# A decoder layer on eight cores: the second FFN down phase ordered by block, and the mixer's norms and one residual moved into it

## The chip, the cores and the metric

The kernel runs on one Trainium2 chip with 8 cores. Every core runs the same program on its own part of the data: one prompt sequence and 16 of the 128 sample rows. A core has TensorE (PE, matrix products into PSUM), VectorE (DVE), ScalarE (ACT), GpSimd (POOL, which here only issues DMAs) and SyncE (SP, DMAs too). Times are microseconds (us) on the device, of the slowest core; a run's time is a little more than the span from its first to its last instruction.

## The reference

One layer of a decoder: an FFN, a mixer, a second FFN, each between two norms and with a shift, scale and gate from a condition. Cut to what the change touches:

```python
def rms_norm(x, w):
    return x * rsqrt(mean(x * x, axis=-1) + EPS) * w

def layer(x, c, ...):
    h = modulate(rms_norm(x, ln_ffn1_pre), sh1, sc1)
    x = x + 0.5 * g1 * rms_norm(swiglu(h, ffn1_w_gate, ffn1_w_up, ffn1_w_down), ln_ffn1_post)
    h = modulate(rms_norm(x, ln_mix_pre), shm, scm)
    proj = h @ w_in            # u, y, q, f, v, g of the two head groups
    ...                        # RG-LRU and HGRN2
    x = x + gm * rms_norm(mix, ln_mix_post)
    h = modulate(rms_norm(x, ln_ffn2_pre), sh2, sc2)
    x = x + 0.5 * g2 * rms_norm(swiglu(h, ffn2_w_gate, ffn2_w_up, ffn2_w_down), ln_ffn2_post)
```

The prompt has 2048 tokens and D_MODEL 1024 a core; the FFN is 2816 wide (22 chunks of 128, `NJ`). Products are in bf16, residuals and norms in float32.

## The kernel before

**Tiling.** Activations lie transposed: 128 partitions of features, tokens in the free dimension. The prompt is four blocks of 512 tokens, numbered 0 to 3; a block of x is 8 chunks of 128 features. An FFN runs in two halves of two blocks; the first FFN's halves are p = 0 (blocks 0, 1) and p = 1 (blocks 2, 3). Each half has a gate/up phase (22 columns j, for both blocks) and a down phase of 16 groups. A group (dc, bi) is 22 matmuls of 128x512 (L967) that make feature chunk dc of block bi of the half, in one of two PSUM banks. A table says which group comes when: in `PLAIN` the two blocks alternate, so a weight column serves two groups. The second half has `SPLIT`: the first 8 groups alternate, then four groups of the half's first block (block 2), then four of its second (block 3). The last four do not run in the phase: they are deferred into the mixer's start, one after each of a few mixer products.

**What the other engines do there.** After each group ScalarE copies the result to regB (L1119, the evacuation) and squares it (L537). VectorE adds the squares of the chunks up (L559), and TensorE sums the total over the partitions (L566); ScalarE then makes rstd of it with Ln and Exp (L593, L595). The same is done meanwhile for the two blocks that come next (here blocks 0 and 1, whose FFN output has been added to x by then): `sums_of` and `scalar_next_half` set which squares go with which group. When their rstd is there, VectorE scales each chunk (`vector_scaled`, L629) and ScalarE adds the shift and writes it to hT (`scalar_shift`, L607), three chunks a group, or in the mixer's start what is left. TensorE may begin group g when the square of group g-2 is done (L965).

**The mixer.** It runs in steps i = 0 to 18, one per pair of head chunk and block (n = i), software-pipelined: step i makes f, u, v, q, g of n = i and finishes n = i-1. The order on each engine is written out by hand: `tensor_prompt`, `scalar_prompt`, `vector_prompt` and, ahead of them, the entry functions. TensorE opens step i with the products of the state (L1984, `tensor_o`), then v (L1887, 32 small matmuls), the statistics (L1921), q, and so on. VectorE in a step does the scan of the logs (L2432), the convolution (L2529 to L2535), khT and khE (L2441, L2445), qT (L2455); then residual work; mixl (L2578); ktok, the copy of the transposed keys (L2463), for which TensorE's state products (L1962) wait; then the recurrence (L2552 to L2568), on (L2497), the state (L2484, L2490), mix (L2513), scT (L2471), gi, gq (L2542, L2503) and the state again.

**The residual.** The FFN output of blocks 2 and 3 is added to x in the mixer: per chunk a pair on VectorE, L629 (scaled by gate and rstd) and L680 (the addition), called by `vector_ffn_residual`. Block 2 has chunks 0 to 2 in the entry, 3 at the end of step 0, 4 and 5 in step 1, 6 and 7 in step 2; block 3 has one chunk in step 2, three in step 3, four in step 4 (the table `RESIDUAL`).

**Weights.** They lie in HBM as float32 and come as bf16 into a ring of 10 slots (`NR`), issued by POOL in the order of use (`ring_load`, L430), each when the slot's last reader is done. A weight column of the down phase is three loads (8, 8 and 6 chunks of 22).

## Time and profile before

| | |
|---|---|
| median of 3 runs | 1416.4 us (1414.76 to 1416.4) |
| the profiled execution's own time | 1415.41 us |
| its span, slowest of 8 cores | 1414.2 us (cores 1408.1 to 1414.2) |
| PE busy | 1303.5 us, 92% |
| DVE busy | 682.1 us, 48% |
| ACT busy | 633.7 us, 45% |
| down-phase matmuls, L967 | 1056, 231.5 us |
| residual additions in the FFNs, L680 | 48, 0.69 us each |
| ring loads of w_down | 62 of 256 KB and 31 of 192 KB, 5.3 and 5.5 us to landing |

A busy share says how much an engine worked, not whether anybody waited for it. PE is the engine with the most work, and mostly waits for nobody; where it does, the other engines' times count. The second half's gate/up phase ends at about 461 us and its down phase runs from there; the mixer's first product is at 523.4 us.

### The profile page before, as it was taken

How to read it: one execution, taken by the hardware profiler on the slowest of the kernel's cores; microseconds unless marked ns; L12 is line 12 of the kernel's file. 1: busy time of each engine (PE TensorE's matmuls, PEld its weight loads, DVE VectorE, ACT ScalarE, POOL GpSimd, SP SyncE). 2: the span in 40 equal slices, each digit the busy share in tenths (PEclk: the TensorE clock that was granted, in tenths of full speed). 3: DMA queues.
4: the chain of work that ended last, by engine and by line, in shares of the span. 5: the costliest groups of instructions: out<-in, count | busy, mean ns of one | idle time of the engine just before them, and what ended most of it. 6: DMA issues, size and time to landing. Idle time of an engine off the chain costs nothing.

```text
span 1414.2 us, 26141 instructions; the slowest of 8 cores (1408.1 to 1414.2 us)
## 1 busy us (share of the span) xinstructions
PE 1303.5 (92%) x8821; PEld 665.9 (47%) x8821; DVE 682.1 (48%) x1253; ACT 633.7 (45%) x1069; POOL 256.9 (18%) x489
## 2 busy tenths in 40 slices
PE   1799999999999998778998987899999999999997
PEld 0355444444444444334454443344444444444787
DVE  2312112345422247888888888476642345422033
ACT  3311113461121467768988887742223462111122
POOL 2212211112221132111221121111111211121000
PEclk8799999999999999989999998999999999999999
DMA  9978986559997598555786674756975845796112
GB/s 198 150 105 118 177 160 85 70 82 140 141 138 108 75 130 122 74 79 77 100 114 95 94 111 68 101 78 116 201 130 83 122 70 95 161 153 102 27 43 81
DMA packets 91361, 154.63 MB, mean 109 GB/s; under 512 B 10208, under 2 KB 32096, under 8 KB 90080
## 3 DMA queue, kind: packets, MB, share of 16 engines
q0 software_dynamic: 69840, 126.97, 64.2%
q1 hardware_dynamic: 21392, 25.99, 5.9%
q8 instruction: 75, 1.23, 0.3%
q14 instruction: 54, 0.44, 0.1%
HBM read 266.82 MB, written 13.05 MB: 198 GB/s over the span
## 4 chain that ended last, share of the span: by engine, by line
PE 75%; DVE 8%; issue 7%; ACT 6%; DMA 3%; DVEq 0%; ACTq 0%; POOLq 0%
PE pb L896 21%; PE pb L907 21%; PE pb L967 12%; PE pb L789 5%; PE pb L1830 5%; PE pb L1899 3%; DMA ring<-w_ada 3%; DVE tmp L629 2%; PE pb L1887 2%; DVE regC L2490 1%; PE pb L460 1%; DVE regC L2566 1%; ACT regA L607 1%; DVE sg L2422 1%; PE pb L1006 1%
## 5 line engine op out<-in xcount | busy, mean ns | idle before, releaser
L896 PE MATMUL pb<-regA,ring 128*128 128x512 bf16 x1408 | 335.1, 381 | 4.1 <-DVE regA L657 2.7
L907 PE MATMUL pb<-regA,ring 128*128 128x512 bf16 x1408 | 333.6, 380 | 0.3 <-ACT rs L1184 0.3
L1255 DVE TENSOR_TENSOR regC<-sg,pb 128x512 bf16<-128x512 f32 x176 | 120.8, 687 | 390.2 <-PE pb L907 365.1
L1085 ACT ACTIVATE sg<-pb 128x512 f32<-128x512 f32 x176 | 105.0, 597 | 407.2 <-PE pb L896 404.0
L967 PE MATMUL pb<-regC,ring 128*128 128x512 bf16 x1056 | 231.5, 379 | 0.0
L907 PEld LDWEIGHTS pb<-regA,ring 128*128 128x128 bf16 x1408 | 138.0, 98 | 168.1 <-issue 3.2
L896 PEld LDWEIGHTS pb<-regA,ring 128*128 128x128 bf16 x1408 | 131.4, 98 | 153.5 <-issue 8.1
L1830 PE MATMUL pb<-regA,ring 128*128 128x512 bf16 x640 | 157.6, 392 | 2.7 <-ACT sqm L2134 1.4
L967 PEld LDWEIGHTS pb<-regC,ring 128*128 128x128 bf16 x1056 | 102.3, 98 | 121.3
L1830 PEld LDWEIGHTS pb<-regA,ring 128*128 128x128 bf16 x640 | 60.6, 100 | 73.8 <-issue 17.5
L430 POOL DMA_DIRECT2D ring<-w_down x93 | 49.1, 529 | 222.6 <-PE pb L967 123.9
L430 POOL DMA_DIRECT2D ring<-w_in x96 | 50.9, 530 | 212.2 <-PE pb L1830 152.5
L430 POOL DMA_DIRECT2D ring<-w_gate x88 | 46.9, 533 | 231.6 <-PE pb L896 196.1
L430 POOL DMA_DIRECT2D ring<-w_up x88 | 46.8, 531 | 163.4 <-PE pb L896 73.8
L559 DVE TENSOR_TENSOR sg<-sg,sqm 128x512 f32<-128x512 f32 x36 | 24.9, 692 | 93.9 <-ACT sqm L537 93.9
L1119 ACT ACTIVATE regB<-pb 128x512 f32<-128x512 f32 x48 | 28.4, 591 | 83.4 <-PE pb L967 83.3
L430 POOL DMA_DIRECT2D ring<-w_ada x72 | 38.3, 537 | 138.0 <-PE pb L896 65.0
L1899 PE MATMUL pb<-regB,ring 128*128 128x512 bf16 x256 | 62.0, 386 | 0.7 <-DVE regC L2503 0.3
L2490 DVE SCALAR_TENSOR_TENSOR regC<-regC,pb 128x128 f32<-128x128 f32 x128 | 44.2, 346 | 13.4 <-PE pb L1962 2.7
L789 PE MATMUL pb<-regC,regB 128*128 128x256 bf16 (+1 forms) x550 | 50.4, 251 | 0.0
L460 PE MATMUL pb<-siluT,ring 128*128 128x17 bf16 x576 | 22.8, 172 | 28.5 <-DMA ring<-w_ada 28.5
L607 ACT ACTIVATE regA<-tmp,shiftT 128x512 bf16<-128x512 f32 x48 | 33.6, 721 | 29.5 <-DVE tmp L629 29.5
(276 smaller groups left out, 1551.5 us busy)
## 6 DMA issues: line engine op xcount, KB each, us to landing
ring<-w_in POOLq DMA_DIRECT2D x96, 256.0 KB, 4.8
ring<-w_gate POOLq DMA_DIRECT2D x88, 256.0 KB, 7.1
ring<-w_up POOLq DMA_DIRECT2D x88, 256.0 KB, 6.7
ring<-w_ada POOLq DMA_DIRECT2D x72, 256.0 KB, 7.2
ring<-w_down POOLq DMA_DIRECT2D x62, 256.0 KB, 5.3
ring<-w_out POOLq DMA_DIRECT2D x40, 256.0 KB, 4.7
xT_sb<-xT SPq DMA_DIRECT2D x4, 2048.0 KB, 14.0
ring<-w_down POOLq DMA_DIRECT2D x31, 192.0 KB, 5.5
```

Of the source, the lines that this page charges most:

```text
L430: pool.dma_start(out=k.ring[i % NR][:, 0:n, :], in_=src).then_inc(k.ld_ring[i % NR], 16)
L460: mm = pe.matmul(k.pb[bank][:, o:o + 17], w[:, c, :], k.siluT[:, c, :], start=(c == 0), stop=(c == 7))
L607: act.activation(out=hT[:, c, :], in_=k.tmp[i % 2][:], func=AF.Identity, bias=k.shT[:, 8 * l + c, 0:1]).then_inc(k.act_h, 1)
L789: mm = pe.matmul(py[:, o * n:(o + 1) * n], w[dc][j // 8][:, j % 8, :], k.actT[bi][:, j, t:t + n], start=(j == 0), stop=(j == NJ - 1))
L896: mm = pe.matmul(pg[:], wg[:, c, :], k.hT[bi][:, c, :], start=(c == 0), stop=(c == 7))
L907: mm = pe.matmul(pu[:], wu[:, c, :], k.hT[bi][:, c, :], start=(c == 0), stop=(c == 7))
L967: mm = pe.matmul(py[:], wd[j // 8][:, j % 8, :], k.actT[bi][:, j, :], start=(j == 0), stop=(j == NJ - 1))
L1085: act.activation(out=k.sg[n % 2][:], in_=k.pb[n % 2][:], func=AF.Silu).then_inc(k.act_silu, 1)
L1255: dve.tensor_tensor(k.actT[bi][:, j, :], k.sg[n % 2][:], k.pb[2 + n % 2][:], ALU.mult).then_inc(k.dve_act, 1)
L1830: mm = pe.matmul(bank[:], w[:, c, :], h[:, c, :], start=(c == 0), stop=(c == 7))
L1899: mm = pe.matmul(bank[:], w[:, c, :], k.mixT[B % 2][:, c, :], start=(c == 0), stop=(c == 7))
L2490: dve.scalar_tensor_tensor(u.St[:, c, :] if c < 7 else S[:], u.St[:, c - 1, :] if c else S[:], u.A8[:, c:c + 1], k.bD[:, c % 4 * 128:c % 4 ...
```

## The change

The second half's down phase has all 8 groups of block 2 first and then those of block 3 (`SPLIT`). Twelve groups still run in the phase, now 8 of block 2 and 4 of block 3, and the last four of block 3 are deferred as before. Each group has a weight column of its own, so the phase visits 12 columns instead of 8, and with the four deferred ones w_down is loaded twice in this half.

The squares of blocks 0 and 1 go two chunks of each block a group, in groups 0 to 3 (`next_chunks`); their sum stands behind group 4 on TensorE, and rstd follows in group 4 on ScalarE. All 16 scaled and shifted chunks go in groups 5 to 8, four a group (`shift_chunks`), so none is left for the mixer's start. The sum over block 2's own squares stands behind group 8, its rstd in ScalarE's group 8, and its residual on VectorE in groups 9 to 11. The mixer keeps block 3's residual, two chunks a step in steps 1 to 4.

```diff
 F1_NORM, F1_SQ = 10, 16
+NEXT_SUM = (8, 4, 8)
 NSUM = 28
 PLAIN = [(g // 2, g % 2) for g in range(16)]
-SPLIT = PLAIN[:8] + [(dc, 0) for dc in range(4, 8)] + [(dc, 1) for dc in range(4, 8)]
+SPLIT = [(dc, 0) for dc in range(8)] + [(dc, 1) for dc in range(8)]
 GROUPS = (PLAIN, SPLIT, PLAIN)
-VISITS = (0, 8, 20)
+VISITS = (0, 8, 24)
...
+def next_chunks(p, g):
+
+    if p == 1:
+        return range(2 * g, 2 * g + 2) if g < 4 else ()
+    return (g,) if g < 8 else ()
+
+
 def sums_of(p, g):
     dc, bi = GROUPS[p][g]
-    return [(("own", bi), dc)] + ([(("next", b), g) for b in range(2)] if g < 8 else [])
+    return [(("own", bi), dc)] + [(("next", b), c) for c in next_chunks(p, g) for b in range(2)]
...
                 gpsimd_last(k, j - (NJ - LAST_B - 2))
-        for dc in range(LAST_B if p == 3 else 0, 8):
+        for dc in range(LAST_B if p == 3 else 0, 12 if p == 1 else 8):
             if p == 3:
...
-    dc = v if v < 8 else v - 4
-    groups = 2 * v + 2 if p != 1 or v < 4 else v + 5
+    dc = v % 8
+    groups = 2 * v + 2 if p != 1 else v + 1
     for q, (lo, hi) in enumerate(DPARTS):
...
         g = 0
-        for dc in range(8):
+        for dc in range(12 if p == 1 else 8):
             wd = [tensor_ring(k, ("down", p, dc, lo)) for lo, hi in DPARTS]
-            for bi in range(1 if p == 1 and dc >= 4 else 2):
-                last = bi == 1 or (p == 1 and dc >= 4)
+            for bi in range(1 if p == 1 else 2):
+                last = bi == 1 or p == 1
                 tensor_down_group(k, p, g, wd, last)
...
-                if g == 8:
+                if g == NEXT_SUM[p]:
                     pe.wait_ge(k.act_silu, 44 * (p + 1))
                         tensor_sum(k, p, ("next", b), k.pb[b])
+                if p == 1 and g == 8:
+                    tensor_down_sum(k, 1, 0)
                 if g == 15:
...
     else:
-        pe.wait_ge(k.act_dsq, 32 * p + (3 * (g - 2) if g < 10 else g + 14) + 1)
+        pe.wait_ge(k.act_dsq, squares_until(p, g - 2))
     for j in range(NJ):
...
+def squares_until(p, g):
+
+    return 32 * p + sum(len(sums_of(p, i)) for i in range(g)) + 1
+
+
 def tensor_deferred(k, d):
-    wd = [tensor_ring(k, ("down", 1, 8 + d, lo)) for lo, hi in DPARTS]
+    wd = [tensor_ring(k, ("down", 1, 12 + d, lo)) for lo, hi in DPARTS]
     tensor_down_group(k, 1, 12 + d, wd, True)
...
-def scalar_shifts(k, count):
-
-    for i in range(count):
-        scalar_shift(k, 1, k.hT[k.n_act.tmp // 8 % 2], k.n_act.tmp % 8, k.n_act.tmp)
-        k.n_act.tmp += 1
-
-
 def scalar_entry(k):
-    scalar_shifts(k, 3)
+    k.n_act.tmp += 8
     scalar_down(k, 1, 12)
     scalar_lf(k, 0)
-    scalar_shifts(k, 2)
     scalar_down(k, 1, 13)
...
     scalar_vtok(k, 0)
-    scalar_rstd(k, k.pb[4], 7, k.pe_dsum)
-    scalar_shifts(k, 2)
-    k.n_act.tmp += 16
...
+def shift_chunks(p, g):
+
+    if p == 1:
+        return range(4 * (g - 5), 4 * (g - 4)) if 5 <= g < 9 else ()
+    return range(3 * (g - 10), min(16, 3 * (g - 9))) if g >= 10 else ()
+
+
 def scalar_next_half(k, fi, half, g):
     l, b0 = NEXT[fi, half]
-    first = 8 if p == 1 else 9
-    if g < 8:
+    first = 4 if p == 1 else 9
+    if g == 0:
         for b in range(2):
-            if g == 0:
-                act.wait_ge(*((k.ld_x[2 + b], 16) if p == 0 else (k.dve_x, 16) if p == 1 else (k.m["xadd"], 32)))
-            scalar_sum_square(k, p, ("next", b), g, k.x[:, b0 + b, g, :])
-    elif g == first:
+            act.wait_ge(*((k.ld_x[2 + b], 16) if p == 0 else (k.dve_x, 16) if p == 1 else (k.m["xadd"], 32)))
+    for c in next_chunks(p, g):
+        for b in range(2):
+            scalar_sum_square(k, p, ("next", b), c, k.x[:, b0 + b, c, :])
+    if g == first:
         for b in range(2):
             scalar_rstd(k, k.pb[b], 4 * p + 1 + b, k.pe_dsum)
-    elif g > first:
-        if g == first + 1:
-
-            act.wait_ge(k.pe_up, 44 * (p + 1))
-        for i in range(3 * (g - first - 1), min(16, 3 * (g - first))):
-            scalar_shift(k, l, k.hT[i // 8], i % 8, k.n_act.tmp)
-            k.n_act.tmp += 1
+    if g == first + 1:
+
+        act.wait_ge(k.pe_up, 44 * (p + 1))
+    for i in shift_chunks(p, g):
+        scalar_shift(k, l, k.hT[i // 8], i % 8, k.n_act.tmp)
+        k.n_act.tmp += 1
+    if p == 1 and g == 8:
+        scalar_rstd(k, k.pb[4], 7, k.pe_dsum)
...
                     vector_sum(k, p, which, c)
-                if g == 8:
+                if g == NEXT_SUM[p]:
                     k.n_dve.tmp_free = {}
-                first = 9 if p == 1 else 10
-                for i in range(3 * (g - first), min(16, 3 * (g - first + 1))) if g >= first else ():
+                for i in shift_chunks(p, g):
                     vector_scaled(k, ln, b0 + i // 8, i % 8)
                         vector_sample_end(k, 1)
+                if p == 1 and g >= 9:
+                    vector_ffn_residual(k, 2, range(3 * (g - 9), min(8, 3 * (g - 8))))
             if p == 2:
...
 def gpsimd_prompt(k):
-    gpsimd_down(k, 1, 8)
+    gpsimd_down(k, 1, 12)
     gpsimd_in(k, "f", 0, 12)
-    gpsimd_down(k, 1, 9)
+    gpsimd_down(k, 1, 13)
     gpsimd_in(k, "u", 0, 0)
-    gpsimd_down(k, 1, 10)
+    gpsimd_down(k, 1, 14)
     for i in range(NU + 3):
...
     tensor_deferred(k, 0)
-    tensor_down_sum(k, 1, 0)
     tensor_f(k, 0)
...
             scalar_rstd(k, k.pb[7], 8, k.pe_dsum)
+            k.n_act.tmp += 8
         if 0 <= i - 1 < NU:
...
-RESIDUAL = {1: ((2, range(4, 6)),), 2: ((2, range(6, 8)), (3, range(0, 1))), 3: ((3, range(1, 4)),),
-            4: ((3, range(4, 8)),)}
+RESIDUAL = {i: ((3, range(2 * i - 2, 2 * i)),) for i in range(1, 5)}
...
             vector_state(k, i, 1)
-        if i == 0:
-            vector_ffn_residual(k, 2, range(3, 4))
     for dc in range(8):
...
-def vector_scaled_next(k, chunks):
-
-    for i in chunks:
-        vector_scaled(k, 1, i // 8, i % 8)
-
-
 def vector_entry(k):
     dve, m = k.nc.vector, k.m
-    vector_scaled_next(k, range(9, 12))
     vector_sum(k, 1, ("own", 1), 4)
-    dve.wait_ge(k.pe_down, 28)
     dve.memset(k.cP, 0.0).then_inc(m["zero"], 1)
     dve.memset(k.hst, 0.0).then_inc(m["zero"], 1)
-    vector_scaled_next(k, range(12, 14))
     vector_bc(k, 0)
...
     vector_ktok(k, 0)
-    vector_scaled_next(k, range(14, 16))
-    vector_ffn_residual(k, 2, range(0, 3))
     vector_sum(k, 1, ("own", 1), 7)
...
         if c == 0:
-            k.nc.vector.wait_ge(k.act_y, 28 if blk == 2 else 32)
+            k.nc.vector.wait_ge(k.act_y, 24 if blk == 2 else 32)
         vector_residual(k, blk, c, k.yv[blk - 2][:, c, :], k.G[0])
```

How the order of instructions moves. ScalarE, from the evacuation of a down group on: before, group 8 with the rstd of blocks 0 and 1, and groups 9 and 10 with three shifts each. `regB<-pb` is the evacuation, `regA<-tmp,shiftT` the shifts.

```order
L1119 ACTIVATE regB<-pb 128x512
L537 ACTIVATE sqm<-pb 128x512
L593 ACTIVATE rstd<-pb,eps_col 128x512
L595 ACTIVATE rstd<-rstd 128x512
L593 ACTIVATE rstd<-pb,eps_col 128x512
L595 ACTIVATE rstd<-rstd 128x512
L1119 ACTIVATE regB<-pb 128x512
L537 ACTIVATE sqm<-pb 128x512
L607 ACTIVATE regA<-tmp,shiftT 128x512 x3
L1119 ACTIVATE regB<-pb 128x512
L537 ACTIVATE sqm<-pb 128x512
L607 ACTIVATE regA<-tmp,shiftT 128x512 x3
```

Now, group 4 with that rstd, and groups 5 and 6 with four shifts each:

```order
L1134 ACTIVATE regB<-pb 128x512
L538 ACTIVATE sqm<-pb 128x512
L601 ACTIVATE rstd<-pb,eps_col 128x512
L603 ACTIVATE rstd<-rstd 128x512
L601 ACTIVATE rstd<-pb,eps_col 128x512
L603 ACTIVATE rstd<-rstd 128x512
L1134 ACTIVATE regB<-pb 128x512
L538 ACTIVATE sqm<-pb 128x512
L615 ACTIVATE regA<-tmp,shiftT 128x512 x4
L1134 ACTIVATE regB<-pb 128x512
L538 ACTIVATE sqm<-pb 128x512
L615 ACTIVATE regA<-tmp,shiftT 128x512 x4
```

The rstd stands four groups earlier, and behind each evacuation and square there are four shifts in place of three.

VectorE in mixer step 2, from qT to the first instructions of the recurrence (L2552, L2555): before.

```order
L2455 TENSOR_TENSOR regC<-pb,regC 128x512
L629 SCALAR_TENSOR_TENSOR tmp<-regB,Gcoef,rstd 128x512
L680 TENSOR_TENSOR xT_sb<-xT_sb,tmp 128x512
L629 SCALAR_TENSOR_TENSOR tmp<-regB,Gcoef,rstd 128x512
L680 TENSOR_TENSOR xT_sb<-xT_sb,tmp 128x512
L629 SCALAR_TENSOR_TENSOR tmp<-regB,Gcoef,rstd 128x512
L680 TENSOR_TENSOR xT_sb<-xT_sb,tmp 128x512
L2578 TENSOR_TENSOR regB<-regC 128x512
L2463 COPY regC<-pb 128x512
L2552 SCALAR_TENSOR_TENSOR regC<-regC 128x512
L2555 TENSOR_SCALAR regC<-regC 128x1
```

Now:

```order
L2455 TENSOR_TENSOR regC<-pb,regC 128x512
L637 SCALAR_TENSOR_TENSOR tmp<-regB,Gcoef,rstd 128x512
L688 TENSOR_TENSOR xT_sb<-xT_sb,tmp 128x512
L637 SCALAR_TENSOR_TENSOR tmp<-regB,Gcoef,rstd 128x512
L688 TENSOR_TENSOR xT_sb<-xT_sb,tmp 128x512
L2578 TENSOR_TENSOR regB<-regC 128x512
L2463 COPY regC<-pb 128x512
L2552 SCALAR_TENSOR_TENSOR regC<-regC 128x512
L2555 TENSOR_SCALAR regC<-regC 128x1
```

One pair of a scaled chunk (`tmp<-regB,Gcoef,rstd`) and its addition (`xT_sb<-xT_sb,tmp`) stands no longer between `regC<-pb,regC` (qT) and `regC<-pb` (ktok). Step 3 changes in the same way.

VectorE in mixer step 4: before.

```order
L2455 TENSOR_TENSOR regC<-pb,regC 128x512
L629 SCALAR_TENSOR_TENSOR tmp<-regB,Gcoef,rstd 128x512
L680 TENSOR_TENSOR xT_sb<-xT_sb,tmp 128x512
L629 SCALAR_TENSOR_TENSOR tmp<-regB,Gcoef,rstd 128x512
L680 TENSOR_TENSOR xT_sb<-xT_sb,tmp 128x512
L629 SCALAR_TENSOR_TENSOR tmp<-regB,Gcoef,rstd 128x512
L680 TENSOR_TENSOR xT_sb<-xT_sb,tmp 128x512
L629 SCALAR_TENSOR_TENSOR tmp<-regB,Gcoef,rstd 128x512
L680 TENSOR_TENSOR xT_sb<-xT_sb,tmp 128x512
L2578 TENSOR_TENSOR regB<-regC 128x512
L2463 COPY regC<-pb 128x512
L2552 SCALAR_TENSOR_TENSOR regC<-regC 128x512
```

Now:

```order
L2455 TENSOR_TENSOR regC<-pb,regC 128x512
L637 SCALAR_TENSOR_TENSOR tmp<-regB,Gcoef,rstd 128x512
L688 TENSOR_TENSOR xT_sb<-xT_sb,tmp 128x512
L637 SCALAR_TENSOR_TENSOR tmp<-regB,Gcoef,rstd 128x512
L688 TENSOR_TENSOR xT_sb<-xT_sb,tmp 128x512
L2578 TENSOR_TENSOR regB<-regC 128x512
L2463 COPY regC<-pb 128x512
L2552 SCALAR_TENSOR_TENSOR regC<-regC 128x512
```

Two pairs are gone there.

## Rows read from the trace of the kernel before

**Rows 1.** the page, part 4: shares of the chain that ended last
```profile
PE 75%; DVE 8%; issue 7%; ACT 6%; DMA 3%; DVEq 0%; ACTq 0%; POOLq 0%
```

**Rows 2.** busy time by stage: length, engines busy (instructions), granted clock, DMA share, GB/s
```profile
461.00:557.00 96.00, 92.19 (x463) 42.69 (x462) 48.57 (x83) 58.52 (x95) 23.23 (x44) 1.00 0.84 117
557.00:646.00 89.00, 67.86 (x428) 36.06 (x427) 76.06 (x145) 63.49 (x100) 12.67 (x24) 0.88 0.51 70
558.00:559.00 1.00, 1.00 (x12) 1.00 (x10) 0.90 (x2) 0.91 (x4) 0.00 (x0) 0.50 0.09 16
```

**Rows 3.** TensorE in order of time: start, length, instruction, count, idle before and releaser
```profile
460.76 42.90 PE L967 MATMUL pb<-regC,ring 128*128 128x512 bf16 x198
503.50 0.59 PE L566 MATMUL pb<-my,ones_d 128*128 128x512 bf16 x2
503.93 19.16 PE L967 MATMUL pb<-regC,ring 128*128 128x512 bf16 x88
...
556.93 0.41 PE L1984 MATMUL pb<-regC 128*128 128x64 bf16 x8 [3.25 <-ACT regC L2186]
557.51 3.53 PE L1887 MATMUL pb<-ring,regA 128*128 128x128 bf16 x32 [0.17 <-issue]
```

**Rows 4.** TensorE in order of time, mixer steps 2 to 4
```profile
577.27 0.41 PE L1984 MATMUL pb<-regC 128*128 128x64 bf16 x8 [1.60 <-ACT regC L2186]
...
590.42 0.27 PE L1962 MATMUL pb<-regC 64*128 64x128 bf16 x2 [2.24 <-DVE regC L2463]
...
600.36 0.41 PE L1984 MATMUL pb<-regC 128*128 128x64 bf16 x8 [1.06 <-ACT regC L2186]
600.95 1.95 PE L1887 MATMUL pb<-ring,regA 128*128 128x128 bf16 x32 [0.17 <-issue]
...
612.00 0.27 PE L1962 MATMUL pb<-regC 64*128 64x128 bf16 x2 [1.80 <-DVE regC L2463]
...
621.69 0.59 PE L1984 MATMUL pb<-regC 128*128 128x64 bf16 x8 [0.77 <-ACT regC L2186]
622.28 3.57 PE L1887 MATMUL pb<-ring,regA 128*128 128x128 bf16 x32
...
635.92 0.27 PE L1962 MATMUL pb<-regC 64*128 64x128 bf16 x2 [3.26 <-DVE regC L2463]
...
645.62 0.41 PE L1984 MATMUL pb<-regC 128*128 128x64 bf16 x8 [1.61 <-ACT regC L2186]
```

**Rows 5.** VectorE in order of time, step 2, two residual pairs and L2463
```profile
584.23 0.74 DVE L629 SCALAR_TENSOR_TENSOR tmp<-regB,Gcoef,rstd 128x512 f32<-128x512 f32 x1
...
585.68 0.75 DVE L629 SCALAR_TENSOR_TENSOR tmp<-regB,Gcoef,rstd 128x512 f32<-128x512 f32 x1
...
589.56 0.42 DVE L2463 COPY regC<-pb 128x512 bf16<-128x512 bf16 x1
```

**Rows 6.** VectorE in order of time, down phase, second addition of a pair
```profile
482.79 0.69 DVE L559 TENSOR_TENSOR tmp<-tmp,sqm 128x512 f32<-128x512 f32 x1 [0.30 <-ACT sqm L537]
```

**Rows 7.** ScalarE in order of time, rstd and shifts of groups 8 to 11
```profile
506.15 0.69 ACT L593 ACTIVATE rstd<-pb,eps_col 128x512 f32<-128x512 f32 x1
...
507.47 0.67 ACT L593 ACTIVATE rstd<-pb,eps_col 128x512 f32<-128x512 f32 x1
...
508.94 0.60 ACT L1119 ACTIVATE regB<-pb 128x512 f32<-128x512 f32 x1
...
513.94 0.58 ACT L1119 ACTIVATE regB<-pb 128x512 f32<-128x512 f32 x1
...
523.34 1.39 ACT L607 ACTIVATE regA<-tmp,shiftT 128x512 bf16<-128x512 f32 x2 [0.28 <-DVE tmp L629]
```

**Rows 8.** busy time by stage, two stretches of heavy weight loads
```profile
30.00:40.00 10.00, 3.03 (x51) 1.94 (x48) 0.60 (x2) 0.48 (x1) 3.11 (x6) 0.50 1.07 151
500.00:550.00 50.00, 49.73 (x261) 23.54 (x259) 30.73 (x54) 36.25 (x58) 15.32 (x29) 1.00 1.05 147
```

**Rows 9.** ring loads of line L430, issued 500 to 550 us
```profile
DMA to landing us min/median/max: 5.5/6.8/9.1
```

More of the change, by code:

```diff
@@ L623, in vector_tmp @@
     k.n_dve.tmp += 1
+    r = i // 8
     if i % 8 == 0:
-        dve.wait_ge(k.act_rstd, i // 8 + 1)
+        dve.wait_ge(k.act_rstd, r + 1)
     if i % 2 in k.n_dve.tmp_free:
         dve.wait_ge(*k.n_dve.tmp_free[i % 2])
-    r = i // 8
-    dve.scalar_tensor_tensor(k.tmp[i % 2][:], in0, col, k.rstd[r % len(k.rstd)][:], ALU.mult,
+    dve.scalar_tensor_tensor(k.tmp[i % 2][:], in0, col, k.rstd[r % 2][:], ALU.mult,
                              ALU.mult).then_inc(k.dve_tmp, 1)
@@ L1699, in gpsimd_prompt @@
         if i == 0:
-            gpsimd_down(k, 1, 11)
+            gpsimd_down(k, 1, 15)
         if 0 <= i + 1 < NU:
```

## Prediction, made before the changed kernel was run

> **What bounds the kernel now.** I read the chain that ended last first: 75% of the span is TensorE, 8% VectorE, 6% ScalarE [rows 1]. So a microsecond counts only where TensorE waits. Next, the busy time by stage. From 461 to 557 us (the second down phase and the mixer's start) TensorE is busy 92.2 of 96 us; from 557 to 646 us (mixer steps 1 to 4) only 67.9 of 89 us, while VectorE is busy 76.1, and the granted clock is 0.88 [rows 2]. Then TensorE in order of time. The twelve groups of the phase and the deferred ones run without a gap, 22 matmuls in 4.75 us ((503.50 - 460.76) / 9), until 553.68; the first wait is 3.25 us at 556.93 [rows 3]. That instruction, L1984, opens step 1; it opens step 2 at 577.27, 3 at 600.36, 4 at 621.69 and 5 at 645.62. In steps 2, 3 and 4 it waits 2.24, 1.80 and 3.26 us for L2463, the copy of the transposed keys on VectorE [rows 4]. Last, VectorE there: between the product L2455 and that copy stand the FFN residual pairs (L629, L680), one every 1.46 us (584.23 to 585.68) [rows 5]. The chain of waits runs through them.
>
> **The mixer's steps 1 to 4: the gain.** Residual pairs ahead of L2463 were 2, 3, 3, 4; they become 2, 2, 2, 2. Step 1 is unchanged. Steps 2 and 3 lose one pair each, 1.46 + 1.46 us; step 4 loses two, 2.92 us. Sum: -5.84 us. Does each count in full? TensorE's wait for the copy would go from 2.24 to 0.78 in step 2, from 1.80 to 0.34 in step 3 and from 3.26 to 0.34 in step 4: the copy is still last, so the pairs count in full, with 0.3 us to spare. What follows on VectorE (L2552, the scan, the state) is serial and moves by the same time. Bounds: nothing, if another engine is late by as much at the step's end, to 5.84 plus what the clock gives back (below). I take 5.84: VectorE is the engine with 85% busy and the chain is on it.
>
> **The mixer's start: work that leaves without gain.** Seven scaled chunks, four residual pairs of block 2, the first rstd pair and seven shifts leave the entry and step 0 on VectorE and ScalarE. TensorE is dense there until 553.68 [rows 3], so it covers all of it. The 3.25 us wait at 556.93 stays: TensorE's last sum before it, L566, has to pass through the rstd pair, L2240 and the state copy L2186 on ScalarE, and the order of those four is the same afterwards. Gain 0; if I am wrong, at most the 3.25 us.
>
> **Squares in groups 0 to 3: a small new wait.** The squares of blocks 0 and 1 are now four a group beside the group's own, and the sum on TensorE stands behind group 4, not 8. The last square lands in the group before. Two buffers make ScalarE wait for VectorE: the second addition of a pair takes 0.69 us after 0.29 of waiting [rows 6], the first of a pair follows at once. After group 3 the four therefore end at 482.5, 483.5, 484.2 and 485.1. TensorE ends that group at 479.76 and group 4 at 484.51, and would issue the second of two sums 0.22 later ((503.93 - 503.50) / 2), at 484.73; the last addition's end plus the 0.17 that a handover costs [rows 3] is 485.3. Cost 0.5 us; bounds 0 and 1.2 (one more addition). Behind the sum stands group 5, so TensorE moves as a whole.
>
> **Normalised chunks in groups 5 to 8: a queue on ScalarE.** Before, evacuation to evacuation took 513.94 - 508.94 = 5.00 us with three shifts [rows 7]. Two shifts come every 1.67 us (1.39 and 0.28 of waiting), so the fourth adds 0.67 us. 5.67 against TensorE's 4.75 is a lag of 0.92 us a group. The chain: rstd ends 5.4 us after group 4's end (508.94 - 503.50) on either side, so group 5 is drained at 490.4 in time, 6 at 496.1, 7 at 501.7, 8 at 507.4. Group 8 is the first of block 3: VectorE has no addition there and has two chunks ready, so its four shifts end at 511.6 and the rstd pair (1.32 us, 506.15 to 507.47) at 512.9. Group 9's square is then done at 514.0. TensorE needs it before group 11, whose turn is 484.94 + 0.5 + 6 x 4.75 + 0.22 = 514.2 (484.51 and two sums, six groups, one sum). A tie: cost 0. Bounds: 0, and 1.4 us if VectorE's lead is not there and the shifts end at 513.1. Groups 9 to 11 have nothing else on ScalarE, so the lag is gone by 12. Block 2's residual on VectorE (8 x 1.46 = 11.7 us over three groups of 4.75) ends by about 527 and is waited for by nobody before step 1's squares.
>
> **Weights: twice the rate for eight more groups.** Block by block, each weight column serves one group: 704 KB per 4.75 us is 152 GB/s, where the alternating groups asked for half. Before, this rate begins at about 500 us; now at 461. POOL's queue holds 12 more DMAs (4 columns loaded once more), each behind a ring slot's release, none in front of other work. TensorE never waited in 500 to 550 us, when 147 GB/s moved at a DMA share of 1.05 and loads landed in 6.8 us (at most 9.1) [rows 8, 9]. Ten ring slots give 9 x 1.58 = 14.2 us between release and use, so 5 us remain above the worst. Capacity: 151 GB/s at 1.07 from 30 to 40 us, where weights were waited for. If it is 147, 93 us of it fall behind by 93 x (152 / 147 - 1) = 3.2 us, inside the 7.4 us of slack over the median. Cost 0; bounds 0 and 0.6 us (at 140, which is 147 at a share of 1.00: 93 x (152 / 140 - 1) - 7.4). By the Trainium skill's page "HBM Reference", section "Specifications (TRN2)", a core's share with its pair also streaming is about 358 GB/s; float32 weights are read at twice the landed rate, 304, so its estimate is no stall either, with less margin than before: the sum would be the same.
>
> **Sum.** -5.84 + 0.5 + 0 + 0 = -5.3 us. The profiled execution took 1415.41 us (span 1414.2 and 1.2 around it): 1410.1. It lies 1.0 under the median of the runs (1416.4), so 1411.1 for the median.
>
> **Rivals.**
> *Given back in the down phase by waits and clock (1415.6).* Both bounds above come true (0.5 and 1.4 us) and each new pause is followed by a half-speed stretch. After the 3.25 us pause the clock was 0.50 [rows 2] and 32 small matmuls took 3.53 us where step 3 shows 1.95 [rows 3, 4], 1.6 us each time. -5.84 + 0.5 + 1.4 + 3.2 = -0.8. For it: step 4 opens at half speed (3.57 us for the 32) after a wait of 0.77 us. Against it: neither pause is expected over 1.4 us inside an otherwise dense stage, and in step 3 a 1.06 us wait was followed by full speed (1.95). The Trainium skill's page "TensorE: Matmul & The Clock Gate", section "A second HAM failure mode: psum-queue depth-cycling", says that micro-idles between matmul groups can make the clock swing; by it this rival is the outcome, by rows 4 it depends on the pause.
> *The clock gives more (1407.9).* With 5.8 us less idle, the slow stretches on the chain in steps 4 and 5 (the 32 small matmuls behind 621.69 and, alike, behind 645.62) stay fast: 3.2 us more, -8.5. For it: step 3 opens fast. Against: the idle at each step's end, for the state, is untouched.
> *Weights become the bound, slower (1423.6).* Place: the ring in groups 2 to 11. Price: at 125 GB/s 93 us fall behind by 20, less 7.4 of slack is 12.5 us, minus the 5.3. It decides for slower from about 130 GB/s down (93 x 22 / 130 = 15.7, minus 7.4 = 8.3 against 5.3 + 2.8). Against: no saturated stretch of the rows is below 147.
> That the change does not do what it says I rule out: the order rows show the pairs gone.
>
> **How the numbers follow.** Forecast 0.58, given back 0.21, more by the clock 0.14, weights 0.07. What a measurement of this kernel can tell from no change is about 0.2%, 2.8 us: below 1413.6 is faster. The forecast and the clock's gift lie there: 0.72. Given back is "same": 0.20 with a little of the forecast's tail. Slower 0.08. The range takes in the clock's gift (1406.5) and the rival that gives all back (1416.5), and leaves the weights out.
>
> **What would show it.** Right: L2463's counterpart holds TensorE under 0.5 us in steps 2 to 4; the steps from one L1984 to the next, 23.1, 21.3 and 23.9 us before, become about 21.6, 19.9 and 21.0; the pause at the first of them stays near 3.2 us. The sum behind group 4 waits about 0.5 us, and group 11 starts without a gap. Loads land under 10 us from 465 on. Wrong: TensorE waiting for a ring DMA; gaps above 1 us in the twelve groups, or a clock under 1.00 between 461 and 553; the period of steps 2 to 4 unchanged although the pairs are gone, which would say the chain was not on VectorE.

## The result and the profile after

| | before | after |
|---|---|---|
| median | 1416.4 us (5 runs, 1414.76 to 1416.52) | 1410.15 us (4 runs, 1409.61 to 1410.75) |
| profiled execution | 1415.41 us | 1410.75 us |
| span, slowest core; all cores | 1414.2; 1408.1 to 1414.2 us | 1409.7; 1405.4 to 1409.7 us |
| PE / DVE / ACT busy | 1303.5 / 682.1 / 633.7 us | 1304.0 / 681.9 / 634.6 us |

The ratio after to before is 0.9959, with a 95% interval of 0.9943 to 0.9975. That is 5.8 us (6.2 between the medians), where 5.3 were forecast. The engines do the same work as before; only where it stands has changed. A kernel has now and then an execution in which half of the cores run at a lower granted clock and take 6 to 15% longer, and such runs (one of after's five, at 1601.61 us) are left out of every time and ratio here.

The slowest core of after is core 1, of before core 2. The stages of after, in the columns of [rows 2] (length, engines busy, granted clock, DMA share, GB/s):

```profile
461.00:557.00 96.00, 93.68 (x466) 42.96 (x464) 54.04 (x91) 57.22 (x93) 30.07 (x57) 1.00 1.01 144
500.00:550.00 50.00, 49.84 (x260) 23.47 (x258) 31.60 (x54) 27.99 (x44) 16.25 (x31) 1.00 1.07 152
557.00:641.00 84.00, 67.74 (x420) 35.74 (x420) 69.66 (x135) 64.62 (x101) 12.13 (x23) 0.88 0.56 76
```

From 461 to 557 us VectorE has 54.0 us of work where it had 48.6, weights come at 144 GB/s where they came at 117, and TensorE is still the only engine near its limit. In the mixer's first steps TensorE needs 67.7 us of work as before (67.9) and the stage is shorter, because it idles less.

TensorE of after in order of time, the down phase and the opening of steps 1 to 5 (start, length, instruction, count, idle before and releaser), to be laid beside [rows 3] and [rows 4]:

```profile
462.00 23.91 PE L977 MATMUL pb<-regC,ring 128*128 128x512 bf16 x110
485.74 0.38 PE L567 MATMUL pb<-my,ones_d 128*128 128x512 bf16 x1
486.59 0.38 PE L567 MATMUL pb<-my,ones_d 128*128 128x512 bf16 x1 [0.47 <-DVE my L560]
487.14 19.15 PE L977 MATMUL pb<-regC,ring 128*128 128x512 bf16 x88 [0.17 <-ACT sqm L538]
...
559.02 0.41 PE L1997 MATMUL pb<-regC 128*128 128x64 bf16 x8 [3.25 <-ACT regC L2200]
559.61 3.47 PE L1900 MATMUL pb<-ring,regA 128*128 128x128 bf16 x32 [0.17 <-issue]
...
579.37 0.41 PE L1997 MATMUL pb<-regC 128*128 128x64 bf16 x8 [1.64 <-ACT regC L2200]
...
590.63 0.69 PE L1975 MATMUL pb<-regC 64*128 64x128 bf16 x4 [0.34 <-DVE regC L2463]
...
600.33 0.56 PE L1997 MATMUL pb<-regC 128*128 128x64 bf16 x8 [0.41 <-ACT regC L2200]
...
610.50 0.69 PE L1975 MATMUL pb<-regC 64*128 64x128 bf16 x4 [0.34 <-DVE regC L2463]
...
617.05 2.89 PE L1843 MATMUL pb<-regA,ring 128*128 128x512 bf16 x8
620.56 0.59 PE L1997 MATMUL pb<-regC 128*128 128x64 bf16 x8 [0.62 <-ACT regC L2200]
...
631.82 0.69 PE L1975 MATMUL pb<-regC 64*128 64x128 bf16 x4 [0.34 <-DVE regC L2463]
...
641.52 0.46 PE L1997 MATMUL pb<-regC 128*128 128x64 bf16 x8 [0.19 <-ACT regC L2200]
```

L1997 is the L1984 of before, L1975 the L1962, L1900 the L1887. The wait for the copy (L2463) is 0.34 us in each of steps 2, 3 and 4, where it was 2.24, 1.80 and 3.26 [rows 4]. The pause at the first L1997 is still 3.25 us. The new thing is the wait of 0.47 between the two sums behind group 4.

The same starts on all eight cores give these means, in us; "stretch" is from the first matmul of the down phase to the L1984/L1997 that opens step 1, and a step is from one such product to the next:

| | stretch | step 1 | step 2 | step 3 | step 4 | step 5 |
|---|---|---|---|---|---|---|
| before | 96.17 | 20.33 | 22.69 | 21.34 | 23.50 | 19.80 |
| after | 97.04 | 20.03 | 20.41 | 20.51 | 20.70 | 19.44 |
| difference | +0.88 | -0.29 | -2.28 | -0.82 | -2.81 | -0.35 |

Together -5.68 us (the differences are taken before rounding). Steps 6 to 15 take 212.2 us in both. The down phase starts up to 3.6 us apart on the cores of one execution (458.20 to 461.80 in before), so the spans of two cores do not compare to better than that; these lengths do.

### The profile page after: what moved, and what is told of

Its sections match the earlier page's. It is cut to its first block, busy times and chain, and to the rows that moved or that the text cites. A ratio compares the mean times of both kernels' runs of the same rounds, so it can differ in the third digit from the quotient of the medians.

```text
span 1409.7 us, 26176 instructions; the slowest of 8 cores (1405.4 to 1409.7 us)
## 1 busy us (share of the span) xinstructions
PE 1304.0 (93%) x8821; PEld 664.9 (47%) x8821; DVE 681.9 (48%) x1253; ACT 634.6 (45%) x1069; POOL 262.9 (19%) x501
## 4 chain that ended last, share of the span: by engine, by line
PE 73%; DVE 8%; issue 7%; ACT 7%; DMA 3%; DVEq 1%; ACTq 0%; POOL 0%; POOLq 0%
PE pb L904 21%; PE pb L915 21%; PE pb L977 11%; PE pb L797 5%; PE pb L1843 4%; PE pb L1912 3%; DMA ring<-w_ada 2%; DVE tmp L637 2%; DVE regC L2490 1%; PE pb L1900 1%; DMA ring<-w_up 1%; ACT sqm L538 1%; DVE regC L2566 1%; PE pb L461 1%; ACT regA L615 1%
## 5 line engine op out<-in xcount | busy, mean ns | idle before, releaser
L431 POOL DMA_DIRECT2D ring<-w_down x105 | 55.4, 529 | 214.7 <-PE pb L977 118.9
```

The costliest lines, as they stand in the source:

```text
L431: pool.dma_start(out=k.ring[i % NR][:, 0:n, :], in_=src).then_inc(k.ld_ring[i % NR], 16)
```

## The experiments

Each kernel was timed in turn with the kernel before on the same chip. In the diffs the kernel named first is the base. Theory: the time is made on VectorE between qT and the copy of the transposed keys in steps 2 to 4, by how many residual pairs stand there. First rival: it is made at the mixer's start, from which chunks, pairs and an rstd left.

**1. The residual pairs back at their old places (on the kernel after).** The order of the groups, the squares and the shifts stay as in after.

```diff
-RESIDUAL = {i: ((3, range(2 * i - 2, 2 * i)),) for i in range(1, 5)}
+RESIDUAL = {1: ((2, range(4, 6)),), 2: ((2, range(6, 8)), (3, range(0, 1))), 3: ((3, range(1, 4)),),
+            4: ((3, range(4, 8)),)}
...
-                if p == 1 and g >= 9:
-                    vector_ffn_residual(k, 2, range(3 * (g - 9), min(8, 3 * (g - 8))))
...
+        if i == 0:
+            vector_ffn_residual(k, 2, range(3, 4))
...
     vector_ktok(k, 0)
+    vector_ffn_residual(k, 2, range(0, 3))
```

> The kernel after, with the residual pairs where they were before: block 2's chunks 0 to 2 in the entry, 3 at the end of step 0, 4 to 7 in steps 1 and 2, block 3's one, three and four chunks in steps 2, 3 and 4. The group order, the weights' second loads, the squares and the norms stay as after. Theory (the gain is the four pairs on VectorE's chain): steps 2, 3 and 4 are back at about 23, 21.3 and 24 us, the stretch from the down phase's start to the first state product stays 97.0, and the time is 0.9 above before, 1417.3. Rival (the empty entry and step 0 bring part of it): the time stays below before by 2 us or more, and some step from 0 to 2 is shorter than before.

Measured: 1416.51 us against 1414.96 for before, timed beside it, ratio 1.0009 (0.9999 to 1.002). The stretch is 97.02, steps 2, 3 and 4 are 21.8, 21.6 and 23.4. TensorE's waits for the copy are back in all three steps, on its slowest core (3) as long as before to 0.1 us in steps 3 and 4 and 0.44 us shorter in step 2 (the copy is L2465 in this kernel):

```profile
590.75 0.69 PE L1973 MATMUL pb<-regC 64*128 64x128 bf16 x4 [1.80 <-DVE regC L2465]
...
612.10 0.69 PE L1973 MATMUL pb<-regC 64*128 64x128 bf16 x4 [1.80 <-DVE regC L2465]
...
635.99 0.69 PE L1973 MATMUL pb<-regC 64*128 64x128 bf16 x4 [3.17 <-DVE regC L2465]
```

The whole gain is gone, with the group order, the norms and the doubled weight loads all kept. From the start of the down phase to the end of step 5 the cores take 203.81 us in the mean, the very length of before, against 198.14 in after. So the gain of 5.7 us was the pairs' places alone, and the rival at the mixer's start is out. What else has changed cancels: the stretch is 0.85 us longer than before's, and steps 1 to 5 are 0.86 shorter, all of it in step 2. The ratio, whose interval takes in 1, does not tell such a remainder from nothing. Two reasons for the shorter step 2 stand further down, a pause on VectorE and the clock.

**2. Four of block 3's pairs on one column (on the kernel before).** One pair in step 2, one in step 3 and two in step 4 add one column of 512 instead of all, so these four chunks' FFN output is left out of x but for that column.

```diff
-        vector_residual(k, blk, c, k.yv[blk - 2][:, c, :], k.G[0])
+        vector_residual(k, blk, c, k.yv[blk - 2][:, c, :], k.G[0], 1 if (blk, c) in ((3, 0), (3, 3), (3, 6), (3, 7)) else 512)
```

> The kernel before, with four residual pairs of block 3 working on one column instead of 512 (one in step 2, one in step 3, two in step 4), so those chunks' FFN output is not added. Group order and norms as before. Theory: a pair costs 1.46 us on the chain and its remainder about 0.5, so steps 2 and 3 lose 1.0 each and step 4 2.0 us; 1416.4 - 4 = 1412.4, and the clock may add to it. Rival (the gain needed the entry too): within 1 us of before. Rival (another engine is as late as VectorE): steps 2 to 4 shorten by less than half of that.

Measured: 1411.75 us, ratio 0.9976 (0.9966 to 0.9987). The stretch stays 96.18; steps 2 to 5 are 21.7, 20.7, 21.1 and 19.4, together 4.4 us less than before. (The ratio gives 3.4 us; on two cores steps 6 to 15 take 214.5 us here, about 2 more than in before, and why is not shown.) Here nothing but four pairs' work was touched, and most of the gain is there. It is less than four full pairs because a pair on one column isn't free: in steps 2, 3 and 4 the waits for the copy are 1.20, 0.84 and 1.27 us, so a pair so cut saves 1.04, 0.96 and twice 1.00 us of the 2.24, 1.80 and 3.26 in [rows 4], and keeps close to 0.5.

**3. Block 3's own rstd behind the copy of u (on the kernel after).** After's trace leaves the 3.25 us pause as the largest single wait of this part. ScalarE there, in order of time:

```profile
555.92 0.69 ACT L601 ACTIVATE rstd<-pb,eps_col 128x512 f32<-128x512 f32 x1 [0.99 <-PE pb L567]
556.71 0.63 ACT L603 ACTIVATE rstd<-rstd 128x512 f32<-128x512 f32 x1
557.24 0.80 ACT L2254 ACTIVATE regC<-regC,dcoef 128x512 f32<-128x512 f32 x1
557.95 0.93 ACT L2200 ACTIVATE regC<-regC 128x896 bf16<-128x896 f32 x1
558.78 0.57 ACT L2208 ACTIVATE regC<-pb 128x512 f32<-128x512 f32 x1
```

The rstd waits for TensorE's last sum; L2254 and L2200, for which TensorE waits, stand behind it but need neither. The edit moves the rstd pair two copies back:

```diff
-        if i == 1:
-            scalar_rstd(k, k.pb[7], 8, k.pe_dsum)
-            k.n_act.tmp += 8
         if 0 <= i - 1 < NU:
...
             scalar_ub(k, i)
+        if i == 1:
+            scalar_rstd(k, k.pb[7], 8, k.pe_dsum)
+            k.n_act.tmp += 8
```

> The kernel after, with the rstd of block 3's own squares moved on ScalarE in step 1 from ahead of the decay and the state copy (L2240, L2186 of before) to behind the copy of u. Theory: that rstd and the wait for its sum (1.3 and 1.0 us) are all that stands between step 0 and the state copy, so the first state product comes 2.2 us earlier, its wait falls from 3.25 to about 1.0 us: 1408.2; and if the short pause leaves the clock at 2.4 GHz, the 32 small matmuls behind it take 1.95 instead of 3.5: 1406.7. Rival (the state on VectorE or the table load ends as late): the wait stays above 2.5 us and the time at 1410.5.

Measured: 1405.53 us (1404.42 to 1405.92), ratio 0.9931 (0.9919 to 0.9943), faster than both kernels. The stretch is 94.61, 2.43 less than after's, and step 1 is 19.3. TensorE on its slowest core (2):

```profile
553.65 0.38 PE L567 MATMUL pb<-my,ones_d 128*128 128x512 bf16 x1
554.88 0.41 PE L1997 MATMUL pb<-regC 128*128 128x64 bf16 x8 [0.86 <-ACT regC L2200]
555.47 1.95 PE L1900 MATMUL pb<-ring,regA 128*128 128x128 bf16 x32 [0.17 <-issue]
```

The pause is 0.86 us, and behind it the 32 small matmuls take 1.95 us where they took 3.47. Part of that is taken back at the next wait: L1921 then waits 1.42 us for ScalarE, where it waited 0.51 or 0.62 on the cores of after. From the start of the down phase to the sixteenth L1997 product the eight cores take 3.8 us less than after's in the mean, of them 2.43 before step 1 and 0.74 in it; the two ratios to before differ by 0.0028, 4.0 us.

**4. The same move on the kernel before.**

```diff
-        if i == 1:
-            scalar_rstd(k, k.pb[7], 8, k.pe_dsum)
         if 0 <= i - 1 < NU:
...
             scalar_ub(k, i)
+        if i == 1:
+            scalar_rstd(k, k.pb[7], 8, k.pe_dsum)
```

> The kernel before, with one edit: block 3's own rstd (Ln and Exp) on ScalarE in mixer step 1 stands behind the copy of u instead of ahead of the copy of the state. Theory: the 3.25 us pause at the first product of step 1 is made by the order of those two pairs on ScalarE alone, which is the same in both kernels, so the edit is worth as much here: the stretch from the down phase's start to step 1 goes from 96.2 to 93.8 us, steps 2 to 4 keep their lengths (23, 21, 23 to 24), and the time is about 3 to 5 us under the kernel before of the same call: 1412. Rival: the gain that the edit had on the changed kernel came from the residual pairs that no longer stand there; then the stretch shrinks but step 1 or 2 becomes longer by as much and the time is within 1 us of the kernel before.

Measured: 1412.91 us, ratio 0.9979 (0.9968 to 0.999), 3.0 us, at the lower end of what was expected. The stretch is 94.17, which is 2.0 less and not 2.4. ScalarE and VectorE on the slowest core (1) show what is late next:

```profile
553.91 0.80 ACT L2240 ACTIVATE regC<-regC,dcoef 128x512 f32<-128x512 f32 x1
555.01 0.95 ACT L2186 ACTIVATE regC<-regC 128x896 bf16<-128x896 f32 x1 [0.30 <-DVE regC L2490]
```

```profile
553.31 0.34 DVE L2490 SCALAR_TENSOR_TENSOR regC<-regC,pb 128x128 f32<-128x128 f32 x1
554.12 1.25 DVE L2490 SCALAR_TENSOR_TENSOR regC<-regC,pb 128x128 f32<-128x128 f32 x3 [0.47 <-DVE regC L2490]
```

The copy of the state (L2186) waits 0.30 us for VectorE's state products. Among these stands a pause of 0.47 us, on every core of this kernel and of before; it makes the products 0.36 us later than four in one piece, which is more than the wait. VectorE of after, at the same place on core 1, has no such pause, nor has it in experiment 3, where the state copy follows at once:

```profile
554.05 1.70 DVE L2490 SCALAR_TENSOR_TENSOR regC<-regC,pb 128x128 f32<-128x128 f32 x4
```

The three residual pairs of block 2 that before has in its entry are hardly the cause. VectorE's first state product of step 0 starts 4.59 us ahead of TensorE's last sum in before (548.71 and 553.30, core 2) and 4.76 ahead of it in after (550.63 and 555.39, core 1): without the pairs VectorE waits for ScalarE's last square instead, 5.41 us. Steps 2 to 4 are 22.1, 21.3 and 23.6, in the mean 0.6 shorter in step 2 and the same in step 3; steps 1, 4 and 5 are 0.1 to 0.2 longer each. The 3.25 us are thus made by ScalarE's order in both kernels, and the change neither made nor removed them. That the same edit shortens the stretch by 0.4 more on after goes back, as far as these rows show, to where VectorE's pause falls, and that is luck.

**5. Squares three, two, two, one (on the kernel after).** The last squares of blocks 0 and 1 before the sum are one pair instead of two.

```diff
     if p == 1:
-        return range(2 * g, 2 * g + 2) if g < 4 else ()
+        return (range(0, 3), range(3, 5), range(5, 7), range(7, 8))[g] if g < 4 else ()
```

> The kernel after, with the squares of blocks 0 and 1 spread 3, 2, 2, 1 chunks over groups 0 to 3 instead of 2, 2, 2, 2; group 0's first chunk needs no addition, so it has room. Theory: the last additions end before TensorE reaches the sum behind group 4, the 0.47 and 0.17 us waits there go, and the stretch from the down phase's start to the first state product is 96.2 to 96.4 instead of 97.0 us; 1409.7. Rival (the lag of ScalarE in groups 5 to 8 decides): it comes back as a wait before group 11 and the stretch stays at 97.0.

Measured: 1409.31 us, ratio 0.9959 (0.9946 to 0.9972), which is after's ratio. On all cores the two sums follow each other without a wait, and the stretch is 96.07 in the mean. Core 0:

```profile
481.62 0.59 PE L567 MATMUL pb<-my,ones_d 128*128 128x512 bf16 x2
482.05 19.16 PE L977 MATMUL pb<-regC,ring 128*128 128x512 bf16 x88
```

Group 5 starts 0.43 us behind the first sum, as group 9 does in [rows 3], where after has 1.40 (485.74 to 487.14). That is the 0.97 us that after's stretch has over this one, and with it gone no wait is left in the phase: the lag on ScalarE in groups 5 to 8 costs TensorE nothing. The microsecond didn't reach the end: steps 1 to 5 take 101.7 us here and 101.1 in after, so 0.6 of it is given back there (experiment 9 shows in what way).

**6 and 7. A ring of nine slots, in after and in before.** One load of lead less, everything else as it is.

```diff
-NR = 10
+NR = 9
```

> The kernel after with a weight ring of 9 slots in place of 10, through the whole program. Theory (the loads have room): a slot less leaves 8 x 1.58 = 12.6 us between release and use, the landings in the down phase were 6.4 to 7.1 us by median and 9.3 to 12.9 at most by core, so the stretch from the down phase's start to the first state product stays 97.0 us, with a wait under 1 us on a core or two. Rival (the doubled stream is at the edge of what the DMA gives, and the ring hides it): the stretch grows by over 2 us on most cores.

> The kernel before with a weight ring of 9 slots in place of 10. It shows what the smaller ring costs outside the changed stretch. Theory and rival alike: the stretch from the down phase's start to the first state product stays 96.2 us; what the time grows by comes from the head, where the first weights are waited for, and from the last down phase, and is the same in both kernels.

Measured: after with nine slots 1411.76 us, ratio to before 0.9971 (0.9959 to 0.9983); before with nine 1417.16, ratio 1.0007 (0.9998 to 1.0016). In after three cores of the profiled execution show a wait for weights in the deferred groups, and their stretch is 97.7 to 97.9 instead of 97.0; in before there is none, and the stretch is 96.2 on all. The wait on core 1 of after with nine slots, and below it the landing times of the ring loads issued there from 500 to 550 us:

```profile
533.45 4.91 PE L977 MATMUL pb<-regC,ring 128*128 128x512 bf16 x22 [0.56 <-DMA ring<-w_down]
```

```profile
DMA to landing us min/median/max: 6.0/9.5/12.0
```

In the deferred groups both kernels ask for weights at the same rate; after has done so for 39 us longer. Nine slots thus do not quite carry the longer stretch at the doubled rate, and the next experiment shows that ten have little to spare.

**8. Block 3's first pair ahead of the convolution in step 1 (on the kernel after).** VectorE idles 2.78 us there, for the copy of u.

```diff
-RESIDUAL = {i: ((3, range(2 * i - 2, 2 * i)),) for i in range(1, 5)}
+RESIDUAL = {i: ((3, range(2 * i - 2 + (i == 1), 2 * i)),) for i in range(1, 5)}
...
             vector_bc(k, i)
+            if i == 1:
+                vector_ffn_residual(k, 3, range(0, 1))
             vector_conv(k, i)
```

> The kernel after, with the first residual pair of block 3 moved in step 1 on VectorE from behind the query product to ahead of the convolution, where VectorE stood idle for 2.78 us waiting for the copy of u; its rstd is ready about 0.5 us into that gap. Theory (a pair costs only where VectorE is the last): step 1 was 19.8 to 20.4 us with two pairs behind the query product and loses up to 1.46, but TensorE and the half-speed stretch there may be as late, so step 1 falls by 0.5 to 1.5 us: 1409.5. Rival (step 1 is bound by TensorE at half speed): no change, 1410.5.

Measured: 1408.48 us (1404.99 to 1409.1), ratio 0.9943 (0.9929 to 0.9957). Step 1 is 18.9 (20.0 in after) and step 2 19.9 (20.4), which all cores open at full speed. A pair that fills a gap is free: on core 0 VectorE reaches its copy 7.90 us behind the start of step 1, where after has 9.43, although TensorE waits for the copy of that step in neither kernel. On two cores (4 and 6) a deferred group waited 0.46 and 0.35 us for weights, with all ten slots. Up to there the program is that of after, in whose profiled execution no core waited.

**9. Experiments 3 and 5 together.**

> The kernel after, with both of the two edits that made it faster alone: the rstd of block 3's own squares behind the copy of u (the stretch fell to 94.6 us and the time to 1405.5) and the squares spread 3, 2, 2, 1 (the stretch fell by 0.95). Theory (they touch different waits and add): the stretch is 93.7 us, the time 1404.6. Rival (ScalarE's lag before group 11, a tie until now, shows once the sum waits less): the stretch is 94.2 or more.

Measured: 1405.99 us (1404.95 to 1406.99), ratio 0.9931 (0.9917 to 0.9945). The stretch is 93.64 us on seven cores (94.97 on core 4, where a deferred group waited 1.14 us for weights), as forecast. But step 2 is 20.7 in the mean instead of 20.0, so no time is won over experiment 3. The difference is in the granted clock: six cores open step 2 slowly here, where one did. Core 2 of experiment 3 in 575 to 577 us, and core 1 of this kernel in 576 to 578 (columns as above):

```profile
575.00:576.00 1.00, 1.00 (x22) 1.00 (x20) 0.90 (x2) 1.00 (x3) 0.00 (x0) 1.00 0.99 178
576.00:577.00 1.00, 1.00 (x15) 0.77 (x14) 0.90 (x2) 0.86 (x3) 0.00 (x0) 1.00 0.33 64
```

```profile
576.00:577.00 1.00, 1.00 (x13) 1.00 (x11) 0.90 (x2) 0.91 (x3) 0.00 (x0) 0.50 0.60 115
577.00:578.00 1.00, 1.00 (x12) 1.00 (x11) 0.90 (x2) 0.17 (x1) 0.00 (x0) 0.50 0.00 0
```

The first is at 2.4 GHz and the second at 1.2. The 32 small matmuls that open step 2 take 1.95 us there and 3.29 here:

```profile
574.48 0.41 PE L1997 MATMUL pb<-regC 128*128 128x64 bf16 x8 [1.64 <-ACT regC L2200]
575.07 3.29 PE L1900 MATMUL pb<-ring,regA 128*128 128x128 bf16 x32 [0.18 <-issue]
```

The wait ahead of them (1.64 us) is the same in both kernels. Core 1 of experiment 3 opens step 2 slowly as well (3.57 us) and core 2 does not: same kernel, same wait, another place of the half-speed stretch. What decides the place is not shown.

## Why the prediction came out as it did

**The mixer's steps: the mechanism held, and the sum of its sizes by luck.** The forecast was that TensorE waits for the copy under 0.5 us in steps 2 to 4 (0.34, 0.34, 0.34), that steps 2, 3 and 4 lose 1.46, 1.46 and 2.92 us, and that the chain stays on VectorE. The means are 2.28, 0.82 and 2.81, together 5.91 where 5.84 were forecast. Two of the three terms are off, in opposite directions, and that they cancel so well is luck.

Step 2 lost more. Its third pair cost more than the 1.46 us of [rows 5]. VectorE of before there:

```profile
587.15 0.74 DVE L629 SCALAR_TENSOR_TENSOR tmp<-regB,Gcoef,rstd 128x512 f32<-128x512 f32 x1
588.35 0.69 DVE L680 TENSOR_TENSOR xT_sb<-xT_sb,tmp 128x512 f32<-128x512 f32 x1 [0.46 <-DVE tmp L629]
```

The addition starts 1.20 us behind its product, where the two pairs ahead of it have 0.85 (585.08 behind 584.23). The copy moved by 1.81 us (589.56 is 12.29 behind the step's start in [rows 4, 5]; in after 589.85 is 10.48 behind 579.37): one pair and 0.35. I had read the price of a pair from the first two and applied it to the third. The remaining half microsecond of the mean is the clock's: five cores of after run the 32 small matmuls in 1.95 us and have a step of 20.0 to 20.1, three in 3.3 and have 20.9 to 21.0. In before only one core had the short form of the step (21.7 us), seven the long one (22.8 to 23.1).

Step 3 lost less. Up to the copy's reader it lost the whole 1.46 us: 612.00 - 600.36 = 11.64 before, 610.50 - 600.33 = 10.17 after. From there to step 4 it grew from 9.69 to 10.06, and the forecast's sentence that what follows on VectorE moves by the same time failed there. VectorE of after, the four products of the state:

```profile
613.40 1.24 DVE L2490 SCALAR_TENSOR_TENSOR regC<-regC,pb 128x128 f32<-128x128 f32 x3
615.10 0.35 DVE L2490 SCALAR_TENSOR_TENSOR regC<-regC,pb 128x128 f32<-128x128 f32 x1 [0.46 <-DVE regC L2490]
```

In before the four run in one piece of 1.69 us. The same pause of 0.46, which costs 0.36 more than the usual distance, has left step 2 and turned up in step 3, where TensorE waits for exactly these products (2.12 us at 615.60 against 1.76). On cores 0 and 6 step 3 also opens at half speed (3.52 us for the 32 small matmuls on core 0) and is 21.3 us long, as before; the other six have 20.2 to 20.3.

Step 4 came as forecast: 14.23 to 11.26 us up to the copy's reader, 9.70 behind it in both.

**The mixer's start: gain 0, as forecast,** and experiment 1 shows it: with the pairs back, the length is back, although seven scaled chunks and an rstd are still gone from there. What the forecast called untouched, the 3.25 us pause, is untouched, and experiments 3 and 4 confirm its named cause, the order of four activations on ScalarE. The forecast took that order as given; that it could be changed for 2.4 us in the stretch was not part of it.

**The squares: mechanism right, size too small.** The term was 0.5 us, the stretch grew by 0.88. The last addition ended at 486.45 (485.76 + 0.69) in a phase that began 1.24 us later than before's, which is 485.21 on the forecast's scale, against the 485.1 forecast. The second sum was 0.85 us behind the first instead of 0.22, 0.63 late; the forecast had 0.57. What it left out is the step after: group 5 began 0.55 us after the second sum (486.59 to 487.14), where it is 0.21 in [rows 3]. It did not overlap the sum, which took 0.38, but came 0.17 behind its end. Not every matmul behind a late one does so: L1921, at 565.64 and after a wait of 0.51, had the next one 0.24 behind it. Why group 5 did is open. Together 0.97, less 0.11 that the later, single sum behind group 8 saves. The term's bounds of 0 and 1.2 held it.

**ScalarE's lag in groups 5 to 8: a tie forecast, a tie found.** ScalarE of after, the evacuations of groups 6 to 10 and group 9's square, in order of time:

```profile
498.19 0.58 ACT L1134 ACTIVATE regB<-pb 128x512 f32<-128x512 f32 x1
...
503.83 0.58 ACT L1134 ACTIVATE regB<-pb 128x512 f32<-128x512 f32 x1
...
509.55 0.58 ACT L1134 ACTIVATE regB<-pb 128x512 f32<-128x512 f32 x1
...
514.76 0.58 ACT L1134 ACTIVATE regB<-pb 128x512 f32<-128x512 f32 x1
515.24 0.59 ACT L538 ACTIVATE sqm<-pb 128x512 f32<-128x512 f32 x1
516.28 0.60 ACT L1134 ACTIVATE regB<-pb 128x512 f32<-128x512 f32 x1 [0.45 <-PE pb L977]
```

5.64 and 5.72 us from one to the next, where 5.67 was forecast (6.04 for the first group with shifts, 492.15 to 498.19). Group 9's square ends at 515.83; group 11's turn is at about 516.0 (506.52 + 2 x 4.75). That is 0.2 us in time: TensorE's 88 matmuls from 506.52 on have no gap, and at 516.28 ScalarE waits for TensorE again. Block 2's residual ended at 529.5, not by about 527, since VectorE took it up only at 516.54, behind the addition of group 9's square: nobody waited for it.

**The weights: cost 0 held, the margin was smaller than I put it.** No core of after's profiled execution waits for a ring DMA between 461 and 556 us. On core 1 the loads from 461 to 554 us landed in

```profile
DMA to landing us min/median/max: 3.7/6.4/10.7
```

and on the worst core (2) at most in 13.0, against the "under 10" forecast, which took the 9.1 us of a shorter stretch for the worst. From 500 to 550 us 152 GB/s landed at a share of 1.07, which is the rate the groups ask for. But in experiments 6, 8 and 9 single cores wait once, for 0.4 to 1.1 us: with a slot taken away, with a microsecond of earlier arrival, and in experiment 8 with neither, in a program that is after's up to there. So the 5 us that the forecast saw above the worst landing are about 1 us (14.2 less 13.0), and even that does not hold in every execution. The rival "weights become the bound" put the place at groups 2 to 11, where no core waited in any profiled execution; all the waits stand in the deferred groups behind them, and its price was too high. By the Trainium skill's page "HBM Reference", section "Specifications (TRN2)", a core has about 358 GB/s with its pair streaming. Twice 152 is 304, an estimate of what was read, since the weights are float32 in HBM and land as bf16: the trace agrees in that the stage ran through.

**The rivals.** "Given back" needed half-speed stretches behind the new pauses in the down phase. The granted clock is 1.00 from 461 to 553 us on all eight cores of after, in spite of the 0.47 and 0.17 us. The Trainium skill's page "TensorE: Matmul & The Clock Gate", section "A second HAM failure mode: psum-queue depth-cycling", warns of such micro-idles; two of them in a stage that is else dense did nothing here, and in the mixer, with waits in every step, the clock does swing. "The clock gives more" came in part: step 5 opens slowly on one core where five did and is 0.35 shorter in the mean, and step 4 opens as slowly as before, on five cores in both kernels (3.57 us for the 32 small matmuls on core 1).

## What to carry to other kernels

A residual that nobody waits for is free only where its engine isn't on the chain: count how many such pieces stand between one engine's input and the copy another engine waits for, and spread them evenly or put them into a stage that another engine bounds. When a sum or another short product is moved to an earlier place, price its own wait, and allow for a later start of the product behind it (0.34 us here). Then look at the order on the engine that releases the largest remaining wait: here two activations that nobody needed yet stood ahead of the one TensorE waited for, and moving them was worth about 4 us, beside the 6 of the whole change.

## What the runs showed of the hardware

The lengths of the mixer's steps come in levels, and the levels are the clock's. The 32 matmuls of 128 columns take 1.95 us at full speed and up to 3.6 us, according to how much of a half-speed stretch falls on them. Elsewhere in the step such a stretch can be hidden by the wait that follows: on core 0 of after the eight matmuls ahead of step 2 take 3.27 us where core 1 has 1.89, and the wait behind them is 0.22 where core 1 has 1.64. Where it falls differs between cores of the same execution and shifts with a microsecond of earlier arrival. So an edit of one microsecond in this stage can give anything between nothing (experiment 9 over 3) and more than its size (experiment 3, whose pause is 2.39 us shorter and whose time is 4 us less), and it is judged by the waits it removes on all cores, not by one core's step.

The pause of 0.46 us between two dependent VectorE instructions, which come 0.1 us apart elsewhere, sits at the same instructions of a kernel on all eight cores. In the part looked at it stands twice in before, among the last state products of step 0 and at the addition of step 2's third pair; in after once, at the last of four state products of step 3; and in experiment 1 at none of these, which is why its wait in step 2 is 1.80 us and not 2.24. So it belongs to the program and not to the moment. The edits on ScalarE (experiments 3 and 4), of the squares (5) and of the ring (6, 7) left it at the places of the kernel that they were made on, and so did experiments 2 and 8, which cut pairs down or moved one within step 1; moving pairs between the steps and the down phase (the change, experiment 1) shifted it. Whether it costs anything depends on whether it lands on the chain. What makes it, no run here tells, and it stays open.
